# Overflow blocks of a mixture of experts in three split passes, prepared in the stage before

**Profiler page.** One profiled execution on the slowest core, in us unless ns is written; L12 is line 12 of the kernel. 1 busy time (PEld: TensorE's weight loads), 2 busy tenths in 40 slices (PEclk: granted clock), 3 DMA queues, 4 the chain that ended last, 5 costly groups with the idle time before them and its releaser, 6 DMA issues. The chain is left out here.

```text
span 2837.8 us, 35878 instructions
## 1 busy us (share of the span) xinstructions
PE 2720.9 (96%) x13913; PEld 2391.3 (84%) x13913; DVE 2065.0 (73%) x2797; ACT 1376.1 (48%) x1850; POOL 947.5 (33%) x493
## 2 busy tenths in 40 slices
PE   7999998896999999997988999999999999999999
PEld 4778885685888888863866899999999999999999
DVE  6376646557888888850564689988888768888884
ACT  4232125425777777741342334478878533333332
POOL 1425441231222222211222347533333434444420
PEclk9999999997999999999889999999999999999999
DMA  7336321116999999984310235589999999999993
GB/s 272 111 124 249 108 92 43 62 45 235 353 377 388 381 364 358 361 311 181 126 52 27 100 108 179 188 297 355 349 349 339 372 346 368 371 366 377 373 350 109
DMA packets 174140, 703.44 MB, mean 248 GB/s; under 512 B 24944, under 2 KB 52368, under 8 KB 140176
## 3 DMA queue, kind: packets, MB, share of 16 engines
q1 hardware_dynamic: 90720, 460.18, 44.5%
q0 software_dynamic: 47232, 142.66, 13.6%
q10 hardware_dynamic: 36016, 98.28, 9.3%
HBM read 657.50 MB, written 72.88 MB: 257 GB/s over the span
## 5 line engine op out<-in xcount | busy, mean ns | idle before, releaser
L134 PE MATMUL psum<-h_high,peer_high 128*128 128x384 f32 (+1 forms) x1664 | 570.5, 343 | 7.7 <-DVE peer_low L2408 4.5
L136 PE MATMUL psum<-h_high,peer_low 128*128 128x384 f32 (+1 forms) x1664 | 564.6, 339 | 0.0
L135 PE MATMUL psum<-h_low,peer_high 128*128 128x384 f32 (+1 forms) x1664 | 564.5, 339 | 0.0
L2289 ACT ACTIVATE peer_high<-ring 128x1024 fp32r<-128x1024 f32 x268 | 283.1, 1056 | 327.6 <-PE psum L136 327.6
L2408 DVE TENSOR_TENSOR peer_low<-ring,peer_high 128x1024 fp32r<-128x1024 f32 x216 | 264.4, 1225 | 191.4 <-ACT peer_high L2289 187.3
L128 POOL TENSOR_TENSOR mx_slab_low<-mx_half_slab,mx_slab_high 128x1024 fp32r<-128x1024 f32 x85 | 218.3, 2570 | 399.7 <-ACT mx_slab_high L119 346.1
L134 PEld LDWEIGHTS psum<-h_high,peer_high 128*128 128x128 f32 x1664 | 313.7, 189 | 14.6 <-DVE peer_low L2408 5.1
L1456 DVE TENSOR_TENSOR slab_low_moe<-half_slab_moe,slab_high_moe 128x2048 fp32r<-128x2048 f32 x126 | 285.6, 2287 | 52.0 <-ACT slab_high_moe L1405 51.9
L136 PEld LDWEIGHTS psum<-h_high,peer_low 128*128 128x128 f32 x1664 | 313.3, 188 | 5.3
L135 PEld LDWEIGHTS psum<-h_low,peer_high 128*128 128x128 f32 x1664 | 313.7, 189 | 4.7
L2178 POOL DMA_INDIRECT pe_rows<-in_v_rows,pe_place x128 | 204.5, 1598 | 259.9 <-DVE pe_sums L2515 221.9
(11 more groups left out here) (470 smaller groups left out, 5931.6 us busy)
## 6 DMA issues: line engine op xcount, KB each, us to landing
half_slab_moe<-in_weights SPq DMA_DIRECT2D x128, 1024.0 KB, 7.5
ring<-in_weights SPq DMA_DIRECT2D x162, 512.0 KB, 4.7
hT<-in_weights SPq DMA_DIRECT2D x64, 1024.0 KB, 7.3
ring<-in_v_rows SPq DMA_DIRECT2D x128, 512.0 KB
mx_half_slab<-in_weights SPq DMA_DIRECT2D x44, 1024.0 KB, 5.1
gates_rows<-pe_table ACTq DMA_DIRECT2D x12, 2048.0 KB
pe_gt<-gates_rows ACTq DMA_DIRECT2D x16, 1536.0 KB
gelu_rows<-pe_gl ACTq DMA_DIRECT2D x30, 768.0 KB
```

The source lines that it names most:

```text
L134: pe.matmul(out, w[0], x[0], start=start, stop=False)
L135: pe.matmul(out, w[0], x[1], start=False, stop=False)
L136: return pe.matmul(out, w[1], x[0], start=False, stop=stop)
L2289: act.activation(high[:, g % RING, :], raw[:, g % RING, :], ACT.Copy).then_inc(highs, 1)
```

**Old kernel.**

| what | value |
|---|---|
| median of three runs | 2836.85 us (2835.82 to 2839.76) |
| profiled execution: its own time | 2839.58 us |
| profiled execution: span | 2837.8 us |
| PE busy | 2720.9 us, 96% |
| DVE busy | 2065.0 us, 73% |
| ACT busy | 1376.1 us, 48% |

**Computes.**

```python
def expert_block(args):
    xb, e = args          # up to 128 rows of one expert
    return jnp.dot(jax.nn.silu(jnp.dot(xb, w1[e])) * jnp.dot(xb, w3[e]), w2[e])

y_pad = lax.map(expert_block, (h_pad, block_e)).reshape(P, D)
y_assign = y_pad[dest_of_flat].reshape(T, TOP_K, D)
return jnp.sum(y_assign * weights[:, :, None], axis=1)
```

**Modification.** The overflow's products are made of three passes over split operands. Its slabs have one raw buffer each, and are split in quarters by ACT and DVE into the two slots of the experts' stage. The first block's down slab is loaded, its rows are turned and split, and its gate slab is split, in the experts' stage. The last expert's result is copied out of PSUM and stored in the overflow's stage. In the attention, four gate steps go ahead of the last head's output product, and one normalisation on DVE comes one unit later.

```diff
--- before.py
+++ after.py
@@ -539,10 +539,11 @@
                     n, k = next(steps)
                     gate_steps(n, (k,))
                 swap(u)
+            gate_steps(FILLED, range(0, 4))
             d_output(HEADS - 1)
-            gate_steps(FILLED, range(0, 3))
+            gate_steps(FILLED, range(4, 7))
             d_total_of(HEADS - 1)
-            gate_steps(FILLED, range(3, DC))
+            gate_steps(FILLED, range(7, DC))
             for n in range(FILLED + 1, 8):
                 gate_steps(n, range(DC))
 
@@ -970,7 +971,7 @@
                 if u + 1 < len(units):
                     softmax_max(u + 1)
                 mix(u)
-                if t == ORDER[2] and i >= 1:
+                if t == ORDER[3 if i == HEADS - 1 else 2] and i >= 1:
                     d_norm(i - 1)
                 if t == ORDER[3] and i >= 1:
                     do_lows(i - 1)
@@ -1250,15 +1251,15 @@
     with ExitStack() as own:
         sb = lambda name, shape, dt=F32: own.enter_context(nc.sbuf_tensor("moe_" + name, shape, dt))
         x, x_in = m.moe_x, m.moe_x_in
...
 
@@ -1299,7 +1300,10 @@
             for i in range(2):
                 sp.wait_ge(m.lows, slabs_before(COUNT + i - 3) + 4)
                 sp.dma_start(m.over_w[i], m.weights[bass.ds(e * 3 + (S_MOE + i), 1)].rearrange("a p n -> (a p) n")
-                             ).then_inc(m.over_gu[0], 16)
+                             ).then_inc(m.over_raw[i], 16)
+            sp.wait_ge(m.lows, slabs_before(COUNT))
+            sp.dma_start(m.spare_slab, m.weights[bass.ds(e * 3 + (S_MOE + 2), 1)].rearrange("a p n -> (a p) n")
+                         ).then_inc(m.over_down, 16)
 
         @block.gpsimd
         def _(pool):
@@ -1322,7 +1326,7 @@
                     store(i - 3)
             for i in range(2):
                 gather(E + i, m.over_x[:, i, :], m.over_x_in[i])
-            for i in range(E - 3, E):
+            for i in range(E - 3, E - 1):
                 store(i)
 
         @block.tensor
@@ -1393,6 +1397,13 @@
                     gate_half(i + 1, 1)
                 if i + 2 < E:
                     turn_x(i + 2)
+                if i == E - 1:
+                    pe.wait_ge(m.over_x_in[0], 16)
+                    for k in range(DC):
+                        mm = pe.transpose(m.bank[4 + k // 4][:, (k % 4) * P:(k % 4 + 1) * P],
+                                          m.over_x[:, 0, k * P:(k + 1) * P], m.ident)
+                        if k % 4 == 3:
+                            mm.then_inc(m.over_turned, 1)
                 down(i)
 
         @block.scalar
@@ -1446,7 +1457,14 @@
                     highs(at_up(i + 1))
                 if i + 2 < E:
                     turned(i + 2)
-            out(E - 1)
+            act.wait_ge(m.products, slabs_before(at_up(E - 2) + 1))
+            for n in range(2):
+                act.wait_ge(m.over_turned, n + 1)
+                act.activation(m.over_x_high[:, n * F:(n + 1) * F], m.bank[4 + n][:, :], ACT.Copy).then_inc(m.over_x_highs, 1)
+            act.wait_ge(m.products, slabs_before(at_up(E - 1) + 1))
+            act.wait_ge(m.over_raw[0], 16)
+            for q in range(4):
+                over_high(m, act, m.over_w[0], 0, q)
 
         @block.vector
         def _(dve):
@@ -1492,6 +1510,13 @@
                     low(at_up(i + 1), 1)
                 if i + 2 < E:
                     turned(i + 2)
+            for n in range(2):
+                part = slice(n * F, (n + 1) * F)
+                dve.wait_ge(m.over_x_highs, n + 1)
+                dve.tensor_tensor(m.over_x_low[:, part], m.bank[4 + n][:, :], m.over_x_high[:, part].bitcast(F32),
+                                  ALU.subtract).then_inc(m.over_x_lows, 1)
+            for q in range(4):
+                over_low(m, dve, m.over_w[0], 0, q)
 
 
 def attend_source(m, x):
@@ -2583,23 +2608,37 @@
                 dve.tensor_tensor(xT[:, k, :], m.bank[k][:, :], xT[:, k, :], ALU.add).then_inc(done_out, 1)
 
 
+def over_high(m, act, raw, s, q):
+
+    w = SLAB // 4
+    act.activation(m.high[:, s % 2, q * w:(q + 1) * w], raw[:, q * w:(q + 1) * w], ACT.Copy).then_inc(m.over_highs, 1)
+
+
+def over_low(m, dve, raw, s, q):
+
+    w = SLAB // 4
+    dve.wait_ge(m.over_highs, 4 * s + q + 1)
+    dve.tensor_tensor(m.low[:, s % 2, q * w:(q + 1) * w], raw[:, q * w:(q + 1) * w],
+                      m.high[:, s % 2, q * w:(q + 1) * w].bitcast(F32), ALU.subtract).then_inc(m.over_lows, 1)
+
+
 def stage_overflow(nc, m):
 
 
     F = 512
     with ExitStack() as own:
         sb = lambda name, shape, dt=F32: own.enter_context(nc.sbuf_tensor("ov_" + name, shape, dt))
-        xT = sb("xT", [P, D])
-        gate = sb("gate", [P, F])
-        hid = sb("hid", [P, F])
-        hidT = sb("hidT", [P, F])
+        x_high, x_low = m.over_x_high, m.over_x_low
+        gate, hid = sb("gate", [P, F]), sb("hid", [P, F])
+        hid_high, hid_low = sb("hid_high", [P, F], F32R), sb("hid_low", [P, F], F32R)
         y = sb("y", [P, D])
-        more = sb("more", [P, 3, SLAB])
-        w = [[m.over_w[0], m.over_w[1], m.spare_slab], [more[:, i, :] for i in range(3)]]
-        x, x_in, gu_in = m.over_x, m.over_x_in, m.over_gu
-        down_in = [m.sem(f"ov_down{i}") for i in range(2)]
-        xt_mm, xt_sb, gu, gated, hid_ready, hidt_mm, hidt_sb, y_mm, y_sb, y_out = (
-            m.sem(f"ov_{v}") for v in ("xt_mm", "xt_sb", "gu", "gated", "hid", "hidt_mm", "hidt_sb", "y_mm", "y_sb", "y_out"))
+        raw = [m.over_w[0], m.over_w[1], m.spare_slab]
+        raw_in = [m.over_raw[0], m.over_raw[1], m.over_down]
+        highs, lows = m.over_highs, m.over_lows
+        x, x_in = m.over_x, m.over_x_in
+        xt_mm, xt_high, xt_low = m.over_turned, m.over_x_highs, m.over_x_lows
+        used, gated, hid_ready, hidt_mm, hidt_high, hidt_low, y_sb, y_out = (
+            m.sem(f"ov_{v}") for v in ("used", "gated", "hid", "hidt_mm", "hidt_high", "hidt_low", "y_sb", "y_out"))
         block = own.enter_context(nc.Block(no_gpsimd_drain=True))
         d = m.dram
 
@@ -2615,25 +2654,30 @@
             for x in range(4):
                 sp.dma_start(m.ring[:, x, :], attend_source(m, x)).then_inc(m.ring_in[x], 16)
 
+            def bring(b, i):
+                e = sp.value_load(m.steer[0:1, b:b + 1], min_val=0, max_val=EXPERTS - 1)
+                sp.dma_start(raw[i], m.weights[bass.ds(e * 3 + (S_MOE + i), 1)].rearrange("a p n -> (a p) n")
+                             ).then_inc(raw_in[i], 16)
+
             def body(b):
-                e = sp.value_load(m.steer[0:1, b:b + 1], min_val=0, max_val=EXPERTS - 1)
-                for i in range(3):
-                    if b == 0 and i < 2:
-                        continue
-                    if b >= 2 and i < 2:
-                        sp.wait_ge(gu, 2 * (b - 2) + i + 1)
-                    elif b >= 2:
-                        sp.wait_ge(y_mm, b - 1)
-                    sp.dma_start(w[b % 2][i], m.weights[bass.ds(e * 3 + (S_MOE + i), 1)].rearrange("a p n -> (a p) n")
-                                 ).then_inc((gu_in if i < 2 else down_in)[b % 2], 16)
+                if b >= 1:
+                    sp.wait_ge(lows, 12 * b)
+                    bring(b, 2)
+                if b + 1 < OVER:
+                    sp.wait_ge(lows, 12 * b + 4)
+                    bring(b + 1, 0)
+                    sp.wait_ge(lows, 12 * b + 8)
+                    bring(b + 1, 1)
+                    sp.wait_ge(raw_in[1], 16 * (b + 2))
             each(sp, body)
-            sp.wait_ge(m.over_gu[0], 32)
+            sp.wait_ge(raw_in[1], 16)
+            sp.wait_ge(raw_in[2], 16)
 
         @block.gpsimd
...
+            last = EXPERTS - 1
+            pool.wait_ge(m.moe_y_sb, 2 * last + 2)
+            pool.indirect_dma_start(
+                out=d.y_rows, out_offset=bass.IndirectOffsetOnAxis(ap=m.pairs[:, last:last + 1], axis=0),
+                in_=m.moe_y[:, last % 2, :], in_offset=None, bounds_check=2 * T - 1, oob_is_err=False
+            ).then_inc(m.moe_y_out[last % 2], 16)
             each(pool, body)
             for i in range(2):
                 pool.wait_ge(m.over_x_in[i], 16)
@@ -2655,70 +2705,119 @@
             def turn_x(b):
                 pe.wait_ge(x_in[b % 2], 16 * (b // 2 + 1))
                 if b >= 1:
-                    pe.wait_ge(xt_sb, 2 * b)
+                    pe.wait_ge(xt_low, 2 * b)
                 for k in range(DC):
                     mm = pe.transpose(m.bank[4 + k // 4][:, (k % 4) * P:(k % 4 + 1) * P], x[:, b % 2, k * P:(k + 1) * P], m.ident)
-                mm.then_inc(xt_mm, 1)
+                    if k % 4 == 3:
+                        mm.then_inc(xt_mm, 1)
 
             def body(b):
-                pe.wait_ge(xt_sb, 2 * b + 2)
-                pe.wait_ge(gu_in[b % 2], 32 * (b // 2 + 1))
+                if b >= 1:
+                    pe.wait_ge(gated, b)
+                    pe.wait_ge(hid_ready, b)
                 for i in range(2):
+                    s = 3 * b + i
```

(115 more changed lines are left out.)

**Effect.** Run time went down by 0.56%.

The changed kernel takes 2821.76 us (median of five runs, 2819.47 to 2824.72); the kernel before, run beside it, 2838.11 us (2835.82 to 2839.76). The ratio is 0.9944, 95% interval 0.9933 to 0.9955: about 16 us faster.

The account below looks back on a forecast made before the run. TensorE was taken to bound the three overflow blocks; -15.1 (products) + 3 (chain) - 2.3 (boundary) - 3 (first block) = -17.4 us gave 2820 us, range 2814 to 2830 us.

Parts of the forecast that it names:

- The price of a plain product: Overflow stage: 0.89 us a plain product against 0.68 for three passes, saving 5.0 us a block, 15.1 us from three.
- The longer chain through the hidden rows: Overflow blocks: an added DVE step and a wait in the serial chain cost 1 us a block, 3 us back.
- Splits and loads: Overflow blocks: DVE splits of 14.7 us and slab loads of 18.7 us stay below a 19.5 us block, so hidden.
- The stage boundary: Start of the overflow stage: turning and splitting the first rows earlier starts the first gate product about 2.3 us sooner.
- The first block's extra 3 us: First overflow block, 26.5 us long: without the idle stretch before it, it should lose its extra 3 us.
- The attention's two edits: Attention (mixer): their reordering of work was counted as zero.
- The rival: Overflow stage: with one raw buffer a slab, loads and splits run in turn, ending at 2852 us; chance of slower 0.05.

**Why the prediction was right, and where its terms were not.**

The kernel was forecast to go from 2836.85 to 2820 us because three overflow blocks would lose TensorE time; it takes 2821.76 us, 0.9944 (0.9933 to 0.9955) of the 2838.11 us of the kernel before, run beside it.

**The main cause is the cheaper product.** In the overflow stage a plain float32 product of 128x128 by 128x512 started every 0.858 us (16 gate and up products in 13.73 us), and three passes over split operands take 0.681 us (10.89 us for 16), at a granted clock of 1.00 in both stretches. With 24 products a block and three blocks that is 72 x 0.177 = 12.7 us, out of a total gain of 16.4 us. With all loads, splits and turns ahead left in place and only the kind of product put back, a block went from 19.53 to 23.78 us and the kernel from 2821.76 to 2833.69 us. The Trainium skill, FP8 and Floating Point Precision, TensorE Precision Notes, says that true float32 makes four passes through the array. The traces agree: 0.858 to 0.681 us is 3.8 to 3, close to four passes against three; a pass started every 0.227 us.

**The price of a plain product was read a little too high.** The forecast divided a group's busy time of 7.13 us by its 8 products, 0.89 us each, and compared it with a start-to-start time of 0.68. A group's busy time runs past the start of what follows: 16 products are busy for 13.90 us, and the next instruction starts 13.73 us after the first of them. Between starts a product is 0.858. So the term was 15.1 us and should have been 12.7.

**The longer chain through the hidden rows was read too high as well:** 1 us a block was allowed for the added DVE step, and the blocks, 23.4 us before and 19.53 after, show 4.26 - 3.87 = 0.4 us. The plain product put back into the changed kernel shows the same by itself, 23.78 us a block against 23.40 before. TensorE's wait there grew from 1.0 to 1.4 us. The two errors nearly cancel: a block was to lose 4.0 us and lost 3.87.

**Splits and loads were rightly counted as hidden inside the blocks.** TensorE waits for no split there after the change. But they are hidden by little: when the first block was made 2.7 us shorter, ACT began to wait for the down slabs, up to 1.4 us at a time, and the second and third blocks grew by 1.0 and 0.6 us. In the changed kernel the second block's down slab is issued at 1276.90 us, though its buffer came free at 1272.41, when DVE had split its last quarter: SyncE, which issues the loads, first waits for the up slab to land. The slab lands 7.7 us later, some 0.5 us before ACT begins to split it at 1285.14. That an earlier issue would give more slack was not run.

**The stage boundary came out in size, but by luck.** The forecast was 2.3 us, for the first rows' transposes and copies that no longer stand ahead of the first overflow product. From the last expert's first down product to the first overflow product it is 11.58 us before and 9.44 after, 2.1 us. But 1.6 of them are the down product itself, which ran at a mean granted clock of 0.77 in the trace of the kernel before and at 1.00 after; with the attention's two edits alone, whose code here is that of the kernel before, it ran at 1.00 too, and the whole stretch took 10.21 us, 0.8 more than after the change. From the end of the down product to the first overflow product it is 4.22 us before and 3.71 after: 0.5 us.

**The first block's extra 3 us did not go away; this step was wrong.** The forecast was that preparing the first rows earlier would take away the idle stretch, and with it the slow start. But TensorE still idles 3.71 us at the boundary. By the timeline, its last pass ends at 1252.90 us, DVE's split of the first slab at 1255.05, the other engines start the new stage at 1255.4 and TensorE at 1256.61; a boundary without that split was not run. Its granted clock is then 0.50 of full speed, 1.2 GHz, from 1256 to 1262 us, and the first block takes 22.60 us where the others take 19.5. With eleven products that nothing reads put into that stretch the clock stayed at 1.00 and the block took 19.87 us. The Trainium skill, TensorE: Matmul & The Clock Gate, Wait — 56ns, not 53.3ns?, gives 426.7 ns from start to start for 512 columns at the low clock; the passes of that stretch started every 0.43 us (1257.17, 1257.60, 1258.03), which agrees. The kernel became no faster by it, though (2822.72 us): by its trace 1.6 of the 2.7 us went back in the next two blocks, where ACT waited for loads.

**The attention's two edits were counted as nothing and are worth about 3.6 us by the traces.** With them the router's first product starts at 598.8 us (mean of four traces), without them at 602.4 (two traces). On DVE a reciprocal of 3.35 us stood ahead of the last unit's mix, for which TensorE waited 5.83 us. With the edits the wait is 3.68 us, and the four gate steps fill a pause and part of a slow stretch behind it, worth another 1.6 us. By time alone this is not settled: in the kernel before, the edits alone gave 0.9992 (0.9983 to 1.0001).

**Behind the blocks 0.9 us were lost, in the last scatter of result rows.** From the last y copy to the next stage's first work it takes 7.35 us before and 8.24 after; 8.4 and 8.5 in the two other runs with three passes there, and 7.2 with plain products put back. The last scatter lands 2.6 us after its issue before the change and with plain products, and 3.7 to 3.9 us in the three runs with three passes; GpSimd waits for it, and behind GpSimd the next stage starts. In those three runs, and in no other, a 16 KB packet of an instruction queue moves at the same time. That it holds the scatter up is likely, but not shown: no run takes it out.

Together: -12.7 + 1.2 (chain) - 2.1 - 3.6 + 0.9 = -16.3 us up to the next stage's start, with 16.4 between the medians. That these agree so well is chance: the two traces' spans differ by 18.3 us, and the stages behind, which the change doesn't touch, take from 1492.5 to 1496.1 us in the six traces. In this pair the router's first product starts 2.4 us earlier and the last expert's down product 3.6, though nothing between them was changed; so the terms are good to about 1 us. The forecast's sum of -17.4 us was near for partly the wrong reasons: two terms too large by 2.4 and 3 us (products, first block) stood against one left out (3.6, attention) and one too cautious (1.8, chain), and the term of the boundary was met mostly by a clock that the forecast didn't reckon with.

**The rival did not come about.** It was that one raw buffer a slab makes loads and splits take turns for the six slabs after the first three, and ends at 2852 us. In the changed kernel the fourth slab's load is issued at 1258.85 us already, 2.2 us into the first block. The loads behind it are issued while other slabs are still to be used, gate and up slabs 0.8 us after the last quarter in their buffer is split, down slabs 4.5 and 5.1 us after, so loads and splits of different slabs overlap.

**What to carry to other kernels.**

Price a float32 product by the time between successive starts in a full-clock stretch, not by a group's busy time over its count, and compare the two kinds of product by the same measure. Where splitting engines are idle, three passes over split operands beat plain float32 products (0.681 against 0.858 us here), until loads and splits are what the products wait for. Here the slow-clock start went away when most of the idle stretch did (1.57 us idle instead of 3.71), and even then the next limit took most of the gain back: read first how much slack the loads have. And take a gain apart by stretches before calling a term right: here a term of the right size was mostly the clock of another stretch.

**What was not expected of the hardware.**

The slow stretch of TensorE's clock behind a wait falls on whatever work comes next, so that work put there pays for it: in the attention, behind a wait of 5.83 us, 16 output products took 6.72 us; behind one of 3.68 us and with twelve passes of gate steps ahead of them they took 4.55 us, but those passes took 4.5 us (516.09 to 520.58) where they take 2.7 at the full clock. Nor did equal waits give equal clocks: the last expert's down product, behind a wait of 2.15 us in the kernel before, started its first passes every 0.43 us and took 7.36 us (mean granted clock 0.77), and with the attention's edits alone, behind 2.14 us, it ran at 1.00 throughout and took 5.78 us. And the changed kernel loads two slabs more than it uses: memory reads rise from 657.50 to 661.70 MB, since the third block prepares a fourth one that never runs. No wait of TensorE in the trace hangs on them.
